# Expert stage: stacked high and low token parts for gate and up, fp32 down products out of the raw slot, six raw slots

### Which function is being tuned?

```python
def expert_block(args):
    tok, e = args
    xb = h_pad[tok]                                        # 1024 wide
    hid = jax.nn.silu(xb @ w_gate[e]) * (xb @ w_up[e])     # 256 wide
    return hid @ w_down[e]                                 # 1024 wide
...
out = (out.reshape(p_rows, d_).astype(jnp.float32) * buf_gate[:, None]).astype(h.dtype)
y = jnp.zeros((n + 1, d_), h.dtype).at[buf_tok].add(out)[:n]
```

### What was edited?

In the expert stage the high and the low part of a block's tokens stand side by side in one stationary operand (`st_both`, 2 x 48 columns), so that gate and up are 2 products for each of 8 row blocks in place of 3; rows 0 to 47 of the result hold the sums of the high token parts and rows 48 to 95 those of the low ones, and low by low is now summed too. ScalarE copies both to `gu_sb`, and four fp32 products with `fold` (two identities, one above the other) add the halves and turn them at once. The down projection is four plain fp32 products out of the raw slot; its unit is not split. The block is 48 tokens wide. The raw ring has six slots in this stage, and the slot of a down unit is free only when TensorE has used it. The gate parts have two slots, the up parts one. Outside of the stage, loads of ScalarE's square root table move from the start of a stage to the end of the one before it. The diff, cut to its core; where only new lines of a function are shown, the old ones stand in the kernel above:

```diff
-BLK = 64
+BLK = 48
...
+RING6 = 6
...
-    def raw_slot(u):
-        return u % RAW
+    raw_x = [at("raw_x0", o_m + 4 * KB, [P, UNIT]), at("raw_x1", o_w + 24 * KB, [P, UNIT])]
+    raw6_full = [sem(f"raw6_full{i}") for i in range(RING6)]
+    wide_from, free_after, TOTAL = {}, {}, {}
+    def in_six(u):
+        return wide_from["u"] <= u < wide_from["u"] + 3 * NE + SPLIT
+    def raw_of(u):
+        i = (u - wide_from["u"]) % RING6
+        if not in_six(u):
+            return raw[:, u % RAW, :], raw_full[u % RAW], 16 * sum(v % RAW == u % RAW and not in_six(v) for v in range(u + 1))
+        return (raw[:, (wide_from["u"] + i) % RAW, :] if i < RAW else raw_x[i - RAW][:, :]), raw6_full[i], 16 * ((u - wide_from["u"]) // RING6 + 1)
+    def splits_before(u):
+        i = u - wide_from["u"]
+        if i <= 0:
+            return u
+        if i >= 3 * NE:
+            return u - NE
+        return wide_from["u"] + (i if i < 2 else 2 * ((i + 1) // 3) + (i + 1) % 3)
+    def wait_split(eng, u):
+        eng.wait_ge(lo_ready, splits_before(u) + 1 if isinstance(u, int) else u - (NE - 1))
+    def is_down(u):
+        i = u - wide_from["u"]
+        return i == 3 * NE - 1 or 2 < i < 3 * NE and (i + 1) % 3 == 2
     def load_unit(sp, u, u_reg, view, src):
-        if isinstance(u_reg, int):
-            if u_reg >= RAW:
-                sp.wait_ge(lo_ready, u_reg - RAW + 1)
-        else:
-            sp.wait_ge(lo_ready, u_reg - (RAW - 1))
+        i = u - wide_from["u"]
+        if not isinstance(u_reg, int):
+            sp.wait_ge(lo_ready, u_reg - (NE + RAW - 1))
             pass_wait(sp, "sp")
-        dst = raw[:, raw_slot(u), :]
+        elif RAW <= i < RING6:
+            for name in done:
+                sp.wait_ge(done[name], free_after["stage"])
+        elif 3 * NE + SPLIT <= i < 3 * NE + RAW:
+            sp.wait_ge(lo_ready, wide_from["u"] + 2 * NE)
+        elif u >= RAW:
+            before = u - RING6 if RING6 <= i < 3 * NE + RAW else u - RAW
+            if is_down(before):
+                sp.wait_ge(pe_unit, before + 1)
+            else:
+                wait_split(sp, before)
+        dst, full, _ = raw_of(u)
         if view:
             dst = dst.rearrange(view[0], **view[1])
-        sp.dma_start(dst, src).then_inc(raw_full[raw_slot(u)], 16)
...
+        sp.dma_start(dst, src).then_inc(full, 16)
     whi_x = at("whi_x", o_w + 8 * KB, [P, UNIT], F32R)
     wlo_x = at("wlo_x", o_w + 16 * KB, [P, UNIT], F32R)
...
+    def roots_ahead(act, st):
+        nc.scalar.preload_act_table_set("sqrt_and_others")
...
-            if not loaded:
-                nc.scalar.preload_act_table_set("sqrt_and_others")
...
+    st_both = at("st_both", o_a, [P, 2, KT, 2 * blk], F32R)
+    fold = at("fold", o_w + 6 * KB, [P, blk])
     y_sb = at("y_sb", o_a + 16 * KB, [P, 4, D])
-    g_sb = at("g_sb", o_w, [P, 2, DE])
-    hid = at("hid", o_w + 2 * KB, [P, 2, DE])
-    hT_hi = at("hT_hi", o_w + 4 * KB, [P, 2, 2, P], F32R)
-    hT_lo = at("hT_lo", o_w + 6 * KB, [P, 2, 2, P], F32R)
+    gu_sb = at("gu_sb", o_w, [P, 2, 2 * DE])
+    sg = at("sg", o_w + 4 * KB, [P, 2, 2 * blk])
+    hid = at("hid", o_w + 5 * KB, [P, 2, 2 * blk])
...
+            def raw(self, d, k):
+                i = 3 * (self.p + d) - 1 + k
+                if self.static:
+                    i += 3 * BODY * self.q
+                    if self.e + d == 0 or self.e + d == NE:
+                        i += 1
+                s = i % RING6
+                slot = raw[:, (u0 + s) % RAW, :] if s < RAW else raw_x[s - RAW][:, :]
+                n = i // RING6 if self.static else self.q * (3 * BODY // RING6) + i // RING6
+                return slot, raw6_full[s], n * 16 + 16
+        def gate_parts(odd):
+            return (whi_x[:, :], wlo_x[:, :]) if odd else (whi[:, u0 % SPLIT, :], wlo[:, u0 % SPLIT, :])
+        def up_parts():
+            return whi[:, (u0 + 1) % SPLIT, :], wlo[:, (u0 + 1) % SPLIT, :]
...
+                if a.static:
+                    u = u0 + 3 * a.e - 1 if a.e else u0
+                    for k, w in enumerate((w_gate, w_up)):
+                        load_unit(sp, u + k, u + k, None, w[a.e].rearrange("(p c) n -> p (c n)", c=KT))
+                    if a.e:
+                        load_unit(sp, u + 2, u + 2, ("p (j n) -> p j n", dict(j=2)), w_down[a.e - 1].rearrange("(j p) n -> p j n", p=P))
+                else:
+                    for k, w in enumerate((w_gate, w_up)):
+                        sp.wait_ge(lo_ready, a.e * 2 + (u0 - 3 + k))
+                        pass_wait(sp, "sp")
+                        slot, full, _ = a.raw(0, k)
+                        sp.dma_start(slot, w[bass.ds(a.e, 1)].rearrange("o (p c) n -> p (o c n)", c=KT)).then_inc(full, 16)
+                    sp.wait_ge(pe_unit, a.e * 3 + (u0 - 4))
+                    pass_wait(sp, "sp")
...
+                nc.gpsimd.tensor_copy(st_both[:, b, :, 0:blk], src).then_inc(s_cp, 1)
                 pool.wait_ge(s_cp, a.e + 1)
                 pass_wait(pool, "pool")
-                nc.gpsimd.tensor_tensor(st_lo[:, b, :, 0:blk], src, st_hi[:, b, :, 0:blk].bitcast(F32), ALU.subtract).then_inc(s_stat, 1)
+                nc.gpsimd.tensor_tensor(st_both[:, b, :, blk:M], src, st_both[:, b, :, 0:blk].bitcast(F32), ALU.subtract).then_inc(s_stat, 1)
...
+        def product(pe, e, b, k, parts):
+            pe.wait_ge(lo_ready, e * 2 + (u0 + 1 + k))
+            h, l = (w.rearrange("p (c n) -> p c n", c=KT) for w in parts)
+            for c in range(KT):
+                for m, w_ in enumerate((h, l)):
+                    i = nc.tensor.matmul(PS[0:M, b, k * DE:(k + 1) * DE], st_both[:, b, c, :], w_[:, c, :],
+                                         start=(c == 0 and m == 0), stop=(c == KT - 1 and m == 1))
+            i.then_inc(pe_unit, 1)
+        def add_halves(pe, e, b, had_two):
+            pe.wait_ge(s_gu, e + 1)
+            if had_two:
+                pe.wait_ge(s_hid, e - 1)
+            for k in range(4):
+                i = nc.tensor.matmul(folded(b)[:, k * blk:(k + 1) * blk], gu_sb[0:M, b, k * P:(k + 1) * P], fold[0:M, :], start=True, stop=True)
+            i.then_inc(s_fold, 1)
+        def down(pe, e, b, slot, full, filled, had_two):
+            pe.wait_ge(full, filled)
             pe.wait_ge(s_hid, e + 1)
             if had_two:
                 pe.wait_ge(s_ya, e - 1)
                 pe.wait_ge(s_yd, e - 1)
+            w = slot.rearrange("p (j n) -> p j n", j=2)
             for half in range(2):
                 for j in range(2):
+                    i = nc.tensor.matmul(PS[0:blk, 3 + 2 * b + half, :], hid[:, b, j * blk:(j + 1) * blk], w[:, j, half * 512:(half + 1) * 512],
+                                         start=(j == 0), stop=(j == 1))
             i.then_inc(pe_unit, 1)
         def pe_part(pe):
+            def body(a):
                 b = a.p % 2
                 pe.wait_ge(s_stat, a.e + 1)
                 if a.had(2):
+                    pe.wait_ge(s_gu, a.e - 1)
+                product(pe, a.e, b, 0, gate_parts(b))
                 if a.had(1):
+                    add_halves(pe, a.e - 1, 1 - b, a.had(3))
+                product(pe, a.e, b, 1, up_parts())
                 if a.had(1):
+                    down(pe, a.e - 1, 1 - b, *a.raw(0, 2), a.had(3))
+            pe.wait_ge(s_i2, 1)
             each(pe, body)
+            add_halves(pe, NE - 1, 1, True)
+            down(pe, NE - 1, 1, *raw_of(u0 + 3 * NE - 1), True)
+        def y_out(eng, e, e_at, p, half, s_y):
+            eng.wait_ge(pe_unit, e * 3 + (u0 + 5) if not isinstance(e, int) or e < NE - 1 else u0 + 3 * NE)
+            if not isinstance(e, int) or e >= 4:
+                eng.wait_ge(y_store[p], (e_at.q if e_at.p >= 2 else e_at.q - 1) * 16)
+            src, dst = PS[0:blk, 3 + 2 * (p % 2) + half, :], y_sb[0:blk, p, half * 512:(half + 1) * 512]
             (nc.scalar.activation(dst, src, ACT.Copy) if half == 0 else nc.vector.tensor_copy(dst, src)).then_inc(s_y, 1)
+        def act_silu(act, e, b, had_two):
+            act.wait_ge(s_fold, e + 1)
+            if had_two:
+                act.wait_ge(s_hid, e - 1)
+            nc.scalar.activation(sg[:, b, :], folded(b)[:, 0:M], ACT.Silu).then_inc(s_silu, 1)
         def act_part(act, st):
             def body(a):
+                b = a.p % 2
+                if a.had(2):
+                    y_out(act, a.e - 2, a, (a.p - 2) % 4, 0, s_ya)
+                src, full, filled = a.raw(1, 0)
                 if a.had(1):
+                    act.wait_ge(pe_unit, a.e * 3 + (u0 - 3) if not a.static or a.e > 1 else u0 + 1)
+                act.wait_ge(full, filled)
+                nc.scalar.activation(gate_parts(1 - b)[0], src, ACT.Copy).then_inc(hi_ready, 1)
+                if a.had(1):
+                    act_silu(act, a.e - 1, 1 - b, a.had(3))
+                act.wait_ge(pe_unit, a.e * 3 + (u0 + 1) if a.had(1) else u0 + 2)
```

(129 more changed lines are left out.)

100 lines of the change are left out of this document (16 added, 84 removed).

### What does the profiler show before the change?

The page is one execution under the profiler, slowest core; times in us unless marked ns, Lnnn a source line. Parts: engine busy times, 40 slices in busy tenths (PEclk is TensorE's granted clock), DMA queues, the critical chain, the costliest instruction groups (busy, mean ns, idle before and its releaser), DMA issues.

```text
span 2658.5 us, 34150 instructions
## 1 busy us (share of the span) xinstructions
PE 2448.1 (92%) x13044; PEld 2069.1 (78%) x13044; DVE 1399.6 (53%) x1620; ACT 1136.6 (43%) x1396; POOL 341.3 (13%) x190
## 2 busy tenths in 40 slices
PE   8789599786999999998999789999999998999998
PEld 7567498766889999997688678888887667788886
DVE  3345566635899999998321532263222554433333
ACT  3444555332677777776223322212223662322222
POOL 0000011000545555552100000000000000000000
PEclk9899799987999999999999999999998899999999
DMA  6200000120799999997432023333330004233230
GB/s 223 80 32 33 1 1 1 45 87 0 289 367 382 378 375 380 383 380 288 143 111 80 1 95 95 95 96 102 100 99 0 1 5 139 88 99 102 92 102 33
DMA packets 145193, 359.01 MB, mean 135 GB/s; under 512 B 6620, under 2 KB 82524, under 8 KB 128448
## 3 DMA queue, kind: packets, MB, share of 16 engines
q1 hardware_dynamic: 142736, 346.64, 36.5%
q0 software_dynamic: 2352, 10.89, 1.2%
HBM read 337.57 MB, written 19.93 MB: 134 GB/s over the span
## 4 chain that ended last, share of the span: by engine, by line
PE 81%; DVE 7%; issue 4%; ACT 3%; DMA 3%; POOLq 0%; ACTq 0%; POOL 0%; DVEq 0%; SPq 0%
PE PS L332 23%; PE PS L1885 11%; PE PS L349 9%; PE PS L2721 7%; PE PS L2736 7%; PE PS L1871 6%; PE PS L1256 4%; PE PS L2518 2%; PE PS L2535 2%; PE PS L2559 1%; PE PS L1729 1%; DMA raw<-in_w_down 1%; DVE wlo L256 1%; ACT whi L249 1%; PE PS L837 1%
## 5 line engine op out<-in xcount | busy, mean ns | idle before, releaser
L256 DVE TENSOR_TENSOR wlo<-raw,whi 128x2048 fp32r<-128x2048 f32 x246 | 600.5, 2442 | 631.3 <-ACT whi L249 631.0
L249 ACT ACTIVATE whi<-raw 128x2048 fp32r<-128x2048 f32 x246 | 470.6, 1913 | 518.6 <-PE PS L332 170.1
L332 PE MATMUL PS<-act_hi,whi 128*128 128x512 f32 x688 | 268.9, 391 | 2.8 <-DVEq L2845 2.0
L332 PE MATMUL PS<-act_lo,whi 128*128 128x512 f32 x688 | 268.4, 390 | 0.0
L332 PE MATMUL PS<-act_hi,wlo 128*128 128x512 f32 x688 | 268.2, 390 | 0.0
L1849 POOL TENSOR_TENSOR st_lo<-sorted_h,st_hi 128x512 fp32r<-128x512 f32 x64 | 190.0, 2969 | 11.6 <-POOL st_hi L1846 11.6
L1885 PE MATMUL PS<-whi,st_hi 128*128 128x256 f32 x520 | 153.1, 294 | 7.1 <-POOL st_lo L1849 6.9
L256 DVE TENSOR_TENSOR wlo_x<-raw,whi_x 128x2048 fp32r<-128x2048 f32 x64 | 145.8, 2279 | 22.6 <-ACT whi_x L249 22.3
L332 PEld LDWEIGHTS PS<-act_hi,whi 128*128 128x128 f32 x688 | 129.5, 188 | 30.3 <-ACTq L2845 3.0
L332 PEld LDWEIGHTS PS<-act_hi,wlo 128*128 128x128 f32 x688 | 129.6, 188 | 27.2
L332 PEld LDWEIGHTS PS<-act_lo,whi 128*128 128x128 f32 x688 | 129.6, 188 | 26.7
(11 more groups left out here) (571 smaller groups left out, 5293.0 us busy)
## 6 DMA issues: line engine op xcount, KB each, us to landing
raw<-in_w_up SPq DMA_DIRECT2D x80, 1024.0 KB, 5.4
raw<-in_w_down SPq DMA_DIRECT2D x80, 1024.0 KB, 5.2
raw<-in_w_in SPq DMA_DIRECT2D x66, 1024.0 KB, 5.2
raw<-in_w_gate SPq DMA_DIRECT2D x64, 1024.0 KB, 5.7
y_sorted<-y_sb SPq DMA_DIRECT2D x64, 256.0 KB, 4.5
raw<-in_w_out SPq DMA_DIRECT2D x8, 1024.0 KB, 5.1
raw<-in_w_ml SPq DMA_DIRECT2D x4, 1024.0 KB, 7.8
raw<-in_w_sc SPq DMA_DIRECT2D x4, 1024.0 KB, 5.1
```

The lines of the kernel that those rows point to most:

```text
L249: nc.scalar.activation(parts(u, wide)[0], raw[:, raw_slot(u), :], ACT.Copy).then_inc(hi_ready, 1)
L256: nc.vector.tensor_tensor(lo, raw[:, raw_slot(u), :], hi.bitcast(F32), ALU.subtract).then_inc(lo_ready, 1)
L332: last = nc.tensor.matmul(ps[:, m, :], a, b, start=(c == 0 and k == 0), stop=(c == KT - 1 and k == 2))
```

### What were the times without the change?

| | |
|---|---|
| time, median of 3 runs | 2661.62 us (2658.12 to 2670.07) |
| time of the profiled execution | 2660.4 us |
| its span | 2658.5 us |
| busy: TensorE, VectorE, ScalarE, GpSimd | 92%, 53%, 43%, 13% of the span |
| DMA queue of the loads | 346.64 MB, busy 36.5% of 16 engines' span |
| expert stage, first and last gate or up product | about 671 to 1244 us from the span's start |

### What was expected?

Before, TensorE (8.7 us an expert) and DMA (9.0) bound the expert stage; after, DMA. Stage 13 to 25 us, table loads 2 to 4, the end wait and start sum to about 26 us: 2636 us, range 2616 to 2656.

### Did it help?

New time over old: 0.9852, so faster.

| | before | after |
|---|---|---|
| time, median | 2660.80 us (4 runs, one more than in the table further up) | 2626.93 us (4 runs, 2620.96 to 2629.80) |
| ratio to before | | 0.9852, 95% interval 0.9826 to 0.9878 |
| span of the profiled execution | 2658.5 us | 2624.5 us |

A forecast was written before the change was run, and what follows sets the result against it.

The forecast's parts named there:

- The step that the forecast rests on: Expert stage: after the change the DMA sets the pace, at 8.8 us an expert, perhaps 8.6.
- the terms for the start, the stage and the table loads: Start: zeroing goes, two units fewer loaded ahead, unsized; expert stage: 13 to 25 us; table loads: 2 to 4 us.
- most of 7.4 us: End of the expert stage: the 7.43 us wait for the next weights mostly goes.
- the right step: Expert stage: what is taken from TensorE and VectorE pays only as far as the DMA lets it; no size given.
- The cost of the new products: TensorE, an expert: gate and up 3.8 us, fp32 down 3.6, folding at most 0.9; in all 7.8 to 8.4 us.
- the rival: Expert stage: dearer fp32 down and folding products, or extra blocks, give 2685 us; slower by over 0.5% had chance 0.10.
- The DMA term: Expert stage: 3.34 MB at 380 GB/s saves 0.2 to 0.4 us an expert, 13 to 25 us over 64.
- Its other reason: Expert stage, the rival's second ground: over 48 tokens needs an extra block, serial with its own loads; 2685 us.
- The table loads: Outside the expert stage: moving them to the ends of stages gives 2 to 4 us.
- The step that failed: End of the expert stage: the 7.43 us wait mostly goes, as the ring no longer waits for the down unit's split.
- The start: Start of the expert stage: the zeroing goes, against two units fewer loaded ahead; no size given.

### Why was the prediction right, and where its terms were off?

The forecast was 2636 us, 2616 to 2656; measured were 2626.9 us, 34 us less than before, where 26 had been summed. The step that the forecast rests on held: the DMA engines set the pace, and the stage gains what they gain. That the total came out only 9 us off is partly luck. Up to the last gate or up product the new kernel gained 42.2 us in the profiles, more than the terms for the start, the stage and the table loads add up to (15 to 29 us, and a little for the start); at the end it lost 8.2 us, where most of 7.4 us had been counted as gained.

**The main cause.** The change made the expert stage 30.2 us shorter, from 572.4 to 542.2 us between its first and last gate or up product, because the DMA engines move more and have less to move: 391 GB/s in place of 377, and 3.34 MB an expert in place of 3.41. At the old rate the bytes alone make 9.04 us into 8.87 us, 11 us over 64 experts; the rate makes that 8.55 us, another 20 us. The rate rose because the down unit is no longer split, and because there are six slots in place of four. Before, VectorE was busy for 379 of 400 us and every wait of the load queue for a free slot ended on one of its splits; after, VectorE is busy for 257 us, and the queue waits for TensorE's down products alone (233 of 400 us) with more loads under way meanwhile: an up load lands 10.2 us after its issue, not 5.2. With the third split put back into the new kernel, as work that nothing reads, the rate fell to 355 GB/s and the kernel took 1.005 of before in place of 0.985. That run put the split last on both engines and made the slot wait for it, and so gives its sign and not its exact worth.

**Six slots are the condition.** A down unit that is not split keeps its slot until TensorE has used it. With four slots the new kernel took 2862 us and the DMA engines moved 272 GB/s. In the old kernel, with the products of the low token part left out, six slots gave 0.5% over four, and with three splits the rate stopped at 380 GB/s. The slots and the missing split belong together; the new rate was seen only with both. With blocks of 64 it was 391 GB/s as well, so the block is not what raised it.

**TensorE's saving pays nothing by itself.** The prediction said that TensorE's work pays only as far as the DMA engines let it. That was the right step: with 1.9 us an expert of products left out the old kernel took 1.003 of before, and the new one, with as much left out, 0.985, the same as the new one whole. The cost of the new products was well taken from the fp32 products of the transposes, 0.23 us for 128 columns: the four down products take 3.60 us (3.6 foretold), the folding 0.83 (at most 0.9), gate and up 3.97 (3.8), the whole expert 8.40 (7.8 to 8.4). So the rival, that these products cost more and the time comes to 2685 us, did not come up. The down projection alone got dearer on TensorE, 3.60 us against 2.75 to 3.01 for its twelve fp32r products. The Trainium skill, FP8 and Floating Point Precision, TensorE Precision Notes, says that true fp32 goes through the array in four passes; the trace agrees roughly, 0.90 us for an fp32 product of 512 columns against 0.23 to 0.25 for an fp32r one.

**The DMA term was too small.** It was summed as 13 to 25 us, from 380 GB/s and the smaller store; the stage gave 30. The prediction took the rate of before as nearly a property of the DMA engines (their queue was busy 98.7% of the time) and saw room only in that stretches without stores would run faster, which no run here shows. The rate had room: at a queue share of 100.4% it is 391 GB/s, with the stores in it. Busy time near 100% did not mean that the engines moved as much as they can. The Trainium skill, DMA: Bandwidth & Descriptors, Specifications, gives about 358 GB/s as the limit of HBM for one core; an estimate by that page would put 3.34 MB at 9.3 us an expert and the kernel above the old time. The traces disagree: 391 GB/s over 400 us, and 377 before the change. By the same page, Bandwidth, two cores that stream together get about 358 GB/s each and one alone gets more, and with this kernel's one core the trace agrees.

**The block of 48.** Alone in the old kernel it took 0.997 of before (interval 0.9947 to 0.9988), 3 to 14 us less, at an unchanged 378 GB/s. With blocks of 64 the new kernel took 0.986 (0.9822 to 0.9894), which does not tell a loss of 0 from one of 10 us. Its other reason, an expert with more than 48 tokens and an extra block, did not come up either: the trace has 64 stores, one an expert, and none of the instructions of an extra block.

**The table loads were under-priced.** Expected were 2 to 4 us; moved alone in the old kernel they made it take 0.996 of before, 6 to 14 us less. Four loads of 1.28 us each stood at the start of a stage, and each of them is in the chain that ended last, so all 5.1 us were on the path; the rest of the measured gain is not explained.

**The end did not come earlier.** The step that failed: the wait of 7.43 us for the next layer's first weights would mostly go, since the ring no longer holds them up. The 7.43 us were the time of the transfer; ScalarE itself had waited only 1.0 us for it. And the wait did not go, it grew. The two loads stand in the load queue behind the store of expert 60. That store did not lack its data, which VectorE had copied out by 1189.8 us; it waited 6.2 us for the store of expert 59 to land (2.0 us before the change) and was issued at 1197.4 us. What the load queue waited for, 1189 to 1197.7 us:

```profile
SPq L177 <- DMA y_sorted<-y_sb: 6.2, 1, 6.2
```

So the two loads were issued 3.4 us ahead of the last up product (5.7 us before the change), and ScalarE waited 7.0 us for the first of them, with the SiLU of expert 62 and the copy of the sums of expert 63 behind that wait. The chain of the kernel after, 1196 to 1245 us:

```profile
1199.54 1.92 PE PS L1909 x16
1201.46 5.31 issue
1206.77 6.43 PE PS L1931 x8
1213.19 1.02 PE PS L1919 x8
```

From the last gate or up product to the end, the kernel is 8.2 us longer than before. About 4 us of that lie up to the end of the last down product (17.1 us against 12.9), and 2.8 of them are the lower clock of the four down products above, 6.43 us in place of 3.60. The other 4 us lie in the second layer and are not explained.

**The start.** The zeroing of the stationary tiles is gone, and the first product comes 3.1 us sooner after the sort; whether for that reason was not tested. The two units fewer that are loaded ahead did no visible harm: four loads are issued within 1.5 us when the stage opens.

### What carries over to other kernels?

When two engines and the DMA all stand at nine tenths, take work from one alone in an experiment before believing that it is the limit: a kernel that loses 1.9 us of 8.9 us of products an expert and gets no faster has told where the limit is not. A slot of a ring is held by whatever reads it last; if a change lets a slower reader keep it, count the slots again. A DMA queue that is nearly always busy is not yet at its best rate, and the queue's order can hold a load behind a store that waits for something else, here for another store to land.

### What did the runs show of the hardware that was not expected?

A TensorE with air in its schedule gets a lower granted clock. In 760 to 1160 us the kernel after, busy 394 of 400 us, had 1.00; with the low weight parts left out, busy 330 us, 0.93; with four slots, busy 304 us, 0.91. It is not a matter of the busy time alone: with the third split put back it was busy 360 us and still had 1.00. At the end of the stage, after the gap of 5.3 us shown above, the windows of the kernel after (us, PE, PEld, DVE, ACT, POOL busy, granted clock, DMA share, GB/s) are:

```profile
1206.00:1213.00 7.00, 6.24 (x8) 1.46 (x8) 4.75 (x3) 2.77 (x4) 0.00 (x0) 0.54 0.05 16
1213.00:1219.00 6.00, 4.82 (x17) 1.87 (x16) 1.41 (x3) 1.31 (x3) 0.00 (x0) 1.00 0.14 33
```

0.54 is nearly the 1.2 GHz level; the four down products took 6.43 us there and 3.62 at the next expert. With the low weight parts left out, one set of four down products took 5.10 us in the middle of the stage (from 920 us on), between others of 3.60. In these runs, part of what a lighter TensorE gained was taken back where it had to wait.

GpSimd's copies of the tokens lengthen beside VectorE's splits. The same two instructions in the kernel after, and in the one with four slots, 760 to 1160 us:

```profile
L1899 POOL TENSOR_TENSOR st_both<-sorted_h,st_both 128x384 fp32r<-128x384 f32 x47 | 119.3, 2537 | 8.5 <-POOL st_both L1896 8.5
```

```profile
L1900 POOL TENSOR_TENSOR st_both<-sorted_h,st_both 128x384 fp32r<-128x384 f32 x33 | 31.2, 945 | 6.0 <-POOL st_both L1897 6.0
```

2.54 us against 0.95 for the same shape, where VectorE was busy 257 and 171 of 400 us. In the first kernel one such copy, from 906.2 us on, took 2.95 us and had a split of VectorE beside it from 906.1 to 908.4; in the second the two between 900 and 930 us took 0.86 and 1.00 us, and VectorE was idle beside both. The Trainium skill, SBUF — State Buffer, Who interferes with whom, says that a VectorE instruction with two SBUF inputs contends with a GpSimd instruction that reads SBUF, and the low part of a split is such an instruction; the two durations agree with it. In this window no engine waited for these copies.
